# Two reorderings in a fixed instruction order: a group of scan transposes half a panel later, and one weight slab of a query projection ahead of the first attention scores

## The chip, the cores and the metric

The kernel runs on one core of one Trainium2 chip. The metric is the device time of one execution in microseconds (us), taken as the median of the runs of a kernel. TensorE is called PE in the rows (PEld is its weight load), VectorE is DVE, ScalarE is ACT, GpSimd is POOL and SyncE, which issues the weight transfers, is SP.

## What the reference computes

Two model blocks run one after the other on one sequence of 512 tokens of width 1024, all in 32-bit floats. The first block has a Mamba-2 scan branch and a dilated-window attention branch beside each other, then a gated feed-forward part. The second block has a layer of differential attention and a layer of forgetting attention, each followed by a gated feed-forward part with a short convolution.

Two places matter here. In the scan branch, 2048 channels are cut into 4 groups of 512 and the 512 tokens into 4 chunks of 128. For each group and chunk the kernel computes `y`, multiplies it by `silu(z)`, normalizes it over the group's 512 channels and multiplies by a gain; `y @ w_ssm_out` then mixes all channels:

```
y = ssd_chunked(xs, dt, A, Bm, Cm) + d_skip[:, None] * xs
y = y.reshape(b, S, SSM_D_INNER) * silu(z)
yg = yg * rsqrt(mean(yg * yg, axis=-1) + EPS)      # per group of 512 channels
y_ssm = (yg * ssm_norm) @ w_ssm_out
```

In forgetting attention the scores of a query tile get a decay that comes from a running sum `c` over the tokens, and the first softmax can't start before `c` is known in the right layout:

```
logits = einsum('bqhd,bkhd->bhqk', q, k) + (c[:, :, q0:k_end, None] - c[:, :, None, :k_end])
```

## The kernel before, in words

Every weight matrix streams through SBUF in **slabs** of 256 rows by 256 columns (256 KB). SP fetches a slab into one of 8 raw buffers (L566), POOL splits it into a high and a low part in one of 4 split buffers (L620 and L622), and PE multiplies with both parts, three matmuls for each product (L656 for outputs with tokens on the partitions, L672 for outputs with channels on the partitions). A **panel** is 256 output columns; with 1024 input rows it is 4 slabs, and `half` is two of them. SP may fetch again into a raw buffer once POOL has split its slab, and POOL may overwrite a split buffer once PE has used it (`slab_done`, L617).

All engines run one written-out order. For the scan it is the list `SCAN` (L133 to L159), which PE, ACT and DVE each walk through, taking the tokens that concern them; the order of a token in the list is thus its place in the queue of all three engines. A slab token is PE's alone. Group `_g` has the units `_u = 4 * _g` to `_u + 3`, one for each chunk. For groups 1 to 3 the lines L145 and L146 hold what the change touches. Their tokens:

- `half(_z, panel, n)`: half a panel of the gate projection z, on PE.
- `("xt", u)`: PE transposes a tile of the scan input into a PSUM bank (L872), ACT copies it to SBUF (L1235). Tiles `_u` and `_u + 3` use bank 0 of the PSUM tensor AUX, tiles `_u + 1` and `_u + 2` use bank 3 (`xt_bank`).
- `("Cp", u)`: PE makes the 4 transposes of unit u's normalized output `yn` into bank 0 (L907). ACT copies the bank to the high part `yT_hi` (L1267), DVE subtracts that from the bank to get the low part `yT_lo` (L1727) and with it counts the bank as read.
- `("sil", ("xs", g), 1)`: ACT's silu of two convolved tiles (L1177), which xt tiles `_u + 2` and `_u + 3` transpose. DVE's convolution taps (L1579) come before it.
- `("G", g)`: PE transposes the group's B matrix into bank 1 (L878), DVE copies it.
- `("N", u)`: DVE normalizes unit u's output into one of three `yn` buffers (L1723). A `Cp` waits for it.
- `("epi", z, panel)`: ACT's silu of the gate panel, 4 instructions (L1222). `("ev", ...)`: DVE counts that panel as evicted.
- `("A", u)` and `("D", u)`: products for unit u on PE (L882) and DVE; the decay matrix on ACT (L1242).

Bank 0 is shared: every use of it waits until the use before it has been read. `USE0` (L161) numbers the uses in the order of `SCAN`, and PE waits for the count:

```
elif kind == "Cp":
    pe.wait_ge(yn_ready, u + 1)
    wait(pe, aux0_read, USE0[tok])
```

For units `_u - 2` and `_u - 1` of the group before, the two `Cp` come in group `_g`: `Cp(_u - 2)` follows `xt(_u + 1)` and `Cp(_u - 1)` follows `xt(_u + 2)`.

The two attention layers of the second block walk through `order2` (L237 to L287), again one list for PE, ACT and DVE. Tokens: `S` scores on PE (L998, and the mask at L1001), `M` adds the bias, takes the maximum on DVE (L2082, L2085) and then the exponential on ACT (L1410), `D` the reciprocal of the sum, `T` transposes of the probabilities (L1042), `V` products with the values (L1054), and `slab` weight slabs of the next head pair's projections that PE runs in between. In forgetting attention (`names[0]` is `"q3"`), `M` also waits for the decay rows `negc`. They come by a way of several steps: PE sums up `c` (L1087), ACT copies it to SBUF (L1465), a transfer takes it to DRAM, and once that has landed a second one spreads it over 128 partitions (`load_negc`, L1441). The second scores `S(1)` wait until `M(0)` has read the first scores (`sc_ready`, L995). In the first pair the list begins with `S(0)`, `M(0)`, `D(0)`, `M(1)`, then the two slabs in `lead`, then `S(1)` and `T(0)`.

Of the kernel before, what the change touches and what calls it, by code (L numbers as in the profile page):

```python
# [17 lines left out]
D = 1024  # L18
# [103 lines left out]
def half(key, panel, n):  # L122

    return ("mm", key, panel, 2 * n, 2 * n + 2)
# [8 lines left out]
SCAN = []  # L133
for _g in range(NG):
    _u = 4 * _g
    _z, _so, _xs = ("z", _g), ("so", _g - 1), ("xs", _g + 1)
    _gates = [("epi", _z, 0)], [("ev", _z, 0)], [("epi", _z, 1)], [("ev", _z, 1)]
    if _g == 0:
        SCAN += [("mm", _z, 0, 0, 1), ("xt", 0), ("mm", _z, 0, 1, 2), ("xt", 1), ("sil", ("xs", 0), 1), half(_z, 0, 1), ("xt", 2), ("G", 0)] + _gates[0] + [("D", 0)]
        SCAN += [half(_z, 1, 0), ("xt", 3), ("A", 0), ("D", 1)] + _gates[1] + [half(_z, 1, 1)] + _gates[2] + [("A", 1)] + _gates[3]  # L140
        SCAN += [half(_xs, 0, 0), ("D", 2), ("Bp", 0), half(_xs, 0, 1), ("A", 2), ("N", 0), ("D", 3), ("Bp", 1)]
        SCAN += [half(_xs, 1, 0), ("A", 3), ("N", 1), ("Cp", 0), ("Bp", 2), ("epi", _xs, 0)]
        SCAN += [half(_xs, 1, 1), ("Cp", 1), ("N", 2), ("sil", _xs, 0), ("Bp", 3), ("epi", _xs, 1)]
        continue
    SCAN += [half(_z, 0, 0), ("xt", _u), half(_z, 0, 1), ("xt", _u + 1), ("Cp", _u - 2), ("sil", ("xs", _g), 1), ("G", _g), ("N", _u - 1)]  # L145
    SCAN += _gates[0] + [half(_z, 1, 0), ("xt", _u + 2), ("Cp", _u - 1)] + _gates[1] + [("A", _u), ("D", _u), half(_z, 1, 1), ("xt", _u + 3)]  # L146
    SCAN += _gates[2] + _gates[3] + [("mm", _so, 0), ("A", _u + 1), ("D", _u + 1), ("epi", _so, 0), ("mm", _so, 1), ("Bp", _u), ("epi", _so, 1)]
    SCAN += [("mm", _so, 2), ("N", _u), ("A", _u + 2), ("D", _u + 2), ("epi", _so, 2), ("mm", _so, 3), ("Bp", _u + 1), ("epi", _so, 3)]
    if _g < NG - 1:
        SCAN += [half(_xs, 0, 0), ("Cp", _u), ("N", _u + 1), ("A", _u + 3), ("D", _u + 3), half(_xs, 0, 1), ("Bp", _u + 2), ("Cp", _u + 1)]  # L150
        SCAN += [("epi", _xs, 0), ("sil", _xs, 0), half(_xs, 1, 0), ("N", _u + 2), half(_xs, 1, 1), ("Bp", _u + 3), ("epi", _xs, 1)]
    else:
        SCAN += [half(_va, 0, 0), ("Cp", _u), ("N", _u + 1), ("A", _u + 3), ("D", _u + 3), half(_va, 0, 1), ("Bp", _u + 2), ("Cp", _u + 1)]
        SCAN += [half(_vb, 0, 0), ("N", _u + 2), ("Bp", _u + 3), ("epi", _va, 0), ("mm", _vb, 0, 2, 3), ("Cp", _u + 2), ("N", _u + 3)]
        SCAN += [("mm", _vb, 0, 3, 4), ("epi", _vb, 0), half(_vc, 0, 0), ("Cp", _u + 3), half(_vc, 0, 1), ("epi", _vc, 0)]
# [81 lines left out]
def order2(names):  # L237

    project = "awo" if names[0] == "q2" else "bwo"
    out = [("S", 0), ("M", 0), ("D", 0)]
    late = []
    for j in range(PAIRS):
        fill = [("slab", (n, j + 1), 0, h) for n in names for h in range(4)] if j < PAIRS - 1 else []
        if j == 0:
            lead, fill = fill[:2], fill[2:]  # L250
        for n in range(9 - 2 * (j == 0), len(fill) + 3, 2):
            fill.insert(n, None)
        if j == PAIRS - 1:

            fill = [None] * 2 + [("slab", project, n, k) for k in range(3) for n in range(2)]
        for u in range(8 * j, 8 * j + 8):
            if u < 31:
                out.append(("M", u + 1))

            out += (lead + [("S", 1)]) * (u == 0) + [("W", u - 1)] * (u > 0 and names[0] == "q3") + [("T", u)]  # L260
            if u < 30:
                out.append(("S", u + 2))
            out += [("W", u - 1)] * (u > 0 and names[0] != "q3")
            if u % NB == 2 and u > NB and names[0] == "q2":
                out.append(("Z", (u - 5) // NB))
            if u > 24:
                out.append(("L", u - 25))
            if u < 31:
                out.append(("D", u + 1))
            out += late  # L270
            late = []
            done = (u - 5) // NB
            if u % NB == 1 and u > NB and names[0] == "q2":
                out.append(("Y", done))
            for part in ("V", "X"):
                if part == "X" and u % NB == 2 and u > NB and names[0] == "q2":
                    out.append(("X", done))
                if fill and (j < PAIRS - 1 or part == "X"):
                    t = fill.pop(0)
                    out += [t] * (t is not None)  # L280
                    if t is not None and t[1] != project and t[3] == len(K1024) - 1:
                        late = [("epi", t[1], t[2])]
                if part == "V":
                    out += [("X", done)] * (u % NB == 2 and u > NB and names[0] == "q3") + [("V", u)]
            if u in range(24, 31):
                out.append(("O", u - 24))
    return out + [("W", 31)] + [("Y", 7), ("Z", 7)] * (names[0] == "q2") + [("X", 7), ("O", 7), ("L", 7)]  # L287
# [4 lines left out]
def build(nc, I, out):  # L292
    ctx = ExitStack()
    with ctx:
# [339 lines left out]
        def _(pe):  # L634
# [349 lines left out]
            def attention(names, fox):  # L984
# [19 lines left out]

                tiles = 8 * fox
                for tok in order2(names):
                    kind, u = tok[0], tok[1]
                    if kind == "slab":
# [94 lines left out]
        def _(act):  # L1103
# [290 lines left out]

            def softmax_units(names, fox):
                for tok in order2(names):
                    kind, u = tok[0], tok[1]
                    if kind in ("slab", "epi"):
# [80 lines left out]
        def _(dve):  # L1479
# [576 lines left out]

            def softmax_units(names, fox):
                for tok in order2(names):
                    kind, u = tok[0], tok[1]
                    if kind == "slab":  # L2060
# [153 lines left out]
```

## Time and profile before

| what | value |
|---|---|
| median of 3 runs | 2497.06 us (2496.49 to 2499.13) |
| the profiled execution's own time | 2494.16 us |
| its span in the profile | 2492.3 us |
| PE busy | 2451.5 us, 98% of the span |
| DVE, ACT, POOL busy | 54%, 30%, 65% |
| mean granted TensorE clock | 0.996 of full speed |

The span is what the profiler saw from the first to the last instruction; the execution's own time is 1.86 us longer. Matmuls are pipelined and the end of one is modelled, so a row's length is longer than the step from one start to the next; steps are read from starts.

In the rows, a timeline row gives start, length, engine, line, operation, and in square brackets the idle time of that engine just before and what ended it. Consecutive instructions of one kind are merged ("x4").

### The profile page before, as it was taken

How to read it: one execution, taken by the hardware profiler on the slowest of the kernel's cores; microseconds unless marked ns; L12 is line 12 of the kernel's file. 1: busy time of each engine (PE TensorE's matmuls, PEld its weight loads, DVE VectorE, ACT ScalarE, POOL GpSimd, SP SyncE). 2: the span in 40 equal slices, each digit the busy share in tenths (PEclk: the TensorE clock that was granted, in tenths of full speed). 3: DMA queues.
4: the chain of work that ended last, by engine and by line, in shares of the span. 5: the costliest groups of instructions: out<-in, count | busy, mean ns of one | idle time of the engine just before them, and what ended most of it. 6: DMA issues, size and time to landing. Idle time of an engine off the chain costs nothing.

```text
span 2492.3 us, 38543 instructions
## 1 busy us (share of the span) xinstructions
PE 2451.5 (98%) x13516; PEld 2001.4 (80%) x13516; DVE 1334.3 (54%) x1984; ACT 743.1 (30%) x1361; POOL 1615.4 (65%) x1548
## 2 busy tenths in 40 slices
PE   9999999999999999999999899999999999999998
PEld 7888888888778888887878688888877777888886
DVE  8777775535226333311555569884173345788812
ACT  3564552011232211101344434331032233343300
POOL 8756565755557777766544468887673435888864
PEclk9999999999999999999999999999999999999999
DMA  5433434332323333333322133333232222333321
GB/s 162 125 90 109 111 106 142 99 80 82 85 79 116 101 96 95 96 95 91 110 61 64 51 85 97 96 98 93 77 92 79 77 64 65 97 97 97 97 93 59
DMA packets 238100, 231.18 MB, mean 93 GB/s; under 512 B 16064, under 2 KB 230592, under 8 KB 237976
## 3 DMA queue, kind: packets, MB, share of 16 engines
q1 hardware_dynamic: 214528, 206.82, 28.5%
q10 hardware_dynamic: 23448, 22.61, 3.2%
q8 instruction: 89, 1.46, 0.2%
q14 instruction: 35, 0.29, 0.0%
HBM read 225.06 MB, written 4.84 MB: 92 GB/s over the span
## 4 chain that ended last, share of the span: by engine, by line
PE 70%; DVE 2%; ACT 1%; issue 0%; DMA 0%; SPq 0%; DVEq 0%; ACTq 0%
PE PS L672 42%; PE PS L663 5%; PE PS L664 5%; PE PS L667 5%; PE PS L656 4%; PE PS L747 3%; PE AUX L998 2%; PE AUX L1042 1%; PE AUX L1054 1%; PE AUX L1059 1%; DVE XT L1983 0%; PE AUX L775 0%; PE AUX L781 0%; PE AUX L1019 0%; PE AUX L1001 0%
## 5 line engine op out<-in xcount | busy, mean ns | idle before, releaser
L622 POOL TENSOR_TENSOR wlo<-raw,whi 128x512 fp32r<-128x512 f32 x772 | 1064.5, 1379 | 64.4
L620 POOL TENSOR_SCALAR whi<-raw 128x512 fp32r<-128x512 f32 x772 | 552.9, 716 | 785.7 <-issue 424.8
L672 PE MATMUL PS<-opA_hi,whi 128*128 128x512 f32 x1312 | 524.1, 400 | 1.1 <-DVE cu L1570 0.8
L672 PE MATMUL PS<-opA_hi,wlo 128*128 128x512 f32 x1312 | 511.8, 390 | 0.0
L672 PE MATMUL PS<-opA_lo,whi 128*128 128x512 f32 x1312 | 511.2, 390 | 0.0
L672 PEld LDWEIGHTS PS<-opA_hi,whi 128*128 128x128 f32 x1312 | 246.4, 188 | 60.2 <-issue 7.5
L672 PEld LDWEIGHTS PS<-opA_hi,wlo 128*128 128x128 f32 x1312 | 246.3, 188 | 52.7
L672 PEld LDWEIGHTS PS<-opA_lo,whi 128*128 128x128 f32 x1312 | 246.6, 188 | 49.6 <-issue 1.2
L2008 DVE SCALAR_TENSOR_TENSOR facc<-fu,vec,facc 128x512 f32<-128x512 f32 x176 | 217.3, 1293 | 15.6 <-ACT facc L1382 15.6
L663 PE MATMUL PS<-opA_hi,whi 128*128 128x512 f32 x560 | 221.1, 395 | 1.6 <-DVE XT L1875 0.8
L664 PE MATMUL PS<-opA_hi,wlo 128*128 128x512 f32 x560 | 218.3, 390 | 0.0
L656 PE MATMUL PS<-whi,opA_hi 128*128 128x256 f32 x704 | 206.4, 293 | 1.2 <-DVE v L1770 1.2
L656 PE MATMUL PS<-whi,opA_lo 128*128 128x256 f32 x704 | 199.2, 283 | 0.0
L656 PE MATMUL PS<-wlo,opA_hi 128*128 128x256 f32 x704 | 199.1, 283 | 0.0
L672 PE MATMUL PS<-hid_hi,wlo 128*128 128x512 f32 x480 | 189.6, 395 | 0.0
L672 PE MATMUL PS<-hid_hi,whi 128*128 128x512 f32 x480 | 189.6, 395 | 0.0
L672 PE MATMUL PS<-hid_lo,whi 128*128 128x512 f32 x480 | 189.6, 395 | 0.0
L667 PE MATMUL PS<-opA_lo,whi 128*128 128x512 f32 x560 | 172.6, 389 | 0.0
L656 PEld LDWEIGHTS PS<-whi,opA_hi 128*128 128x128 f32 x704 | 135.0, 192 | 9.1 <-issue 5.3
L656 PEld LDWEIGHTS PS<-whi,opA_lo 128*128 128x128 f32 x704 | 135.2, 192 | 1.4 <-issue 1.2
L656 PEld LDWEIGHTS PS<-wlo,opA_hi 128*128 128x128 f32 x704 | 134.9, 192 | 0.0
L1963 DVE COPY branch<-PS 128x512 f32<-128x512 f32 x32 | 21.0, 687 | 211.1 <-PE PS L672 145.4
(321 smaller groups left out, 3762.4 us busy)
## 6 DMA issues: line engine op xcount, KB each, us to landing
raw<-in_w_in_dram SPq DMA_DIRECT2D x184, 256.0 KB, 2.8
raw<-in_ffn_w_in_dram SPq DMA_DIRECT2D x176, 256.0 KB, 2.8
raw<-in_ffn_w_out_dram SPq DMA_DIRECT2D x88, 256.0 KB, 2.6
raw<-in_a_w_qkv_dram SPq DMA_DIRECT2D x48, 256.0 KB, 2.7
raw<-in_w_ffn_gate_dram SPq DMA_DIRECT2D x44, 256.0 KB, 2.7
raw<-in_w_ffn_up_dram SPq DMA_DIRECT2D x44, 256.0 KB, 2.8
raw<-in_w_ffn_down_dram SPq DMA_DIRECT2D x44, 256.0 KB, 2.6
acs_row<-acs_dram ACTq DMA_DIRECT2D x16, 512.0 KB, 5.7
```

The lines of the kernel that those rows point to most:

```text
L620: nc.gpsimd.tensor_scalar(whi[slot][:], raw[raw_slot][:], 1.0, 1.0, ALU.mult, ALU.mult).then_inc(w_high, 1)
L622: nc.gpsimd.tensor_tensor(wlo[slot][:], raw[raw_slot][:], whi[slot][:].bitcast(F32), ALU.subtract).then_inc(slab_split, 1)
L656: last = nc.tensor.matmul(psum_tm(key, panel)[:, t, :], a, b[:, c, :], start=t % 2 == 0 and k + n == 0, stop=k == total - 1 and n == 2, sk ...
L663: nc.tensor.matmul(psum_fm(key, panel, m), ah, hi[:, k, :], start=k == 0, stop=False)
L664: nc.tensor.matmul(psum_fm(key, panel, m), al, hi[:, k, :], start=False, stop=False)
L667: last = nc.tensor.matmul(psum_fm(key, panel, m), wh[:, c, m * P:(m + 1) * P], lo[:, k, :], start=False, stop=k == total - 1)
L672: last = nc.tensor.matmul(psum_fm(key, panel, m), a, b[:, k, :], start=k + n == 0, stop=k == total - 1 and n == 2)
L747: last = nc.tensor.matmul(psum_fm(key, panel, m), a, b[:, n0, :], start=n0 + n == 0, stop=n0 == SLAB * nk - 1 and n == 2)
L998: last = nc.tensor.matmul(AUX[:, e, 0:width], q2[j % 2][rows, hh, q0:q0 + P], k2[j % 2][rows, hh, 0:width], start=True, stop=True)
L1042: last = nc.tensor.transpose(AUX[:, bank, (b0 + b) * P:(b0 + b + 1) * P], src, ident[:])
L1054: last = nc.tensor.matmul(AUX[q, 3, e * 64:e * 64 + 64], pT[:, e, b, q], v2[j % 2][:, b, hh * P + e * 64:hh * P + e * 64 + 64], start=b == ...
L2008: V.scalar_tensor_tensor(facc[:, j, :], fu[:, j, tap:tap + S], col("ffn_conv_w_2", 132 * l + 44 * tap + FT * half + m + 2 * i), facc[:, j, ...
```

## The change

In groups 1 to 3 of the scan the token `Cp(_u - 2)` goes from behind `xt(_u + 1)` to behind the next half panel, directly ahead of `xt(_u + 2)` and `Cp(_u - 1)`. As all three engines walk through the list, ACT's and DVE's shares of it move too: on ACT behind the `sil` and the gate's `epi`, on DVE behind `G` and `N`. In `order2`, for forgetting attention alone, the first of the two slabs in `lead` (the query projection of the next head pair) goes to the front of the list, ahead of `S(0)`; the other stays ahead of `S(1)`. No instruction is added or taken away.

```diff
@@ -142,8 +142,8 @@
-    SCAN += [half(_z, 0, 0), ("xt", _u), half(_z, 0, 1), ("xt", _u + 1), ("Cp", _u - 2), ("sil", ("xs", _g), 1), ("G", _g), ("N", _u - 1)]
-    SCAN += _gates[0] + [half(_z, 1, 0), ("xt", _u + 2), ("Cp", _u - 1)] + _gates[1] + [("A", _u), ("D", _u), half(_z, 1, 1), ("xt", _u + 3)]
+    SCAN += [half(_z, 0, 0), ("xt", _u), half(_z, 0, 1), ("xt", _u + 1), ("sil", ("xs", _g), 1), ("G", _g), ("N", _u - 1)]
+    SCAN += _gates[0] + [half(_z, 1, 0), ("Cp", _u - 2), ("xt", _u + 2), ("Cp", _u - 1)] + _gates[1] + [("A", _u), ("D", _u), half(_z, 1, 1), ("xt", _u + 3)]
@@ -248,6 +248,8 @@
         if j == 0:
             lead, fill = fill[:2], fill[2:]
+            if names[0] == "q3":
+                out.insert(0, lead.pop(0))
```

## Rows read from the trace of the kernel before

**Rows 1.** The page's first part: busy time, share of the span, instructions.

```profile
PE 2451.5 (98%) x13516; PEld 2001.4 (80%) x13516; DVE 1334.3 (54%) x1984; ACT 743.1 (30%) x1361; POOL 1615.4 (65%) x1548
```

**Rows 2.** Who waited for whom, PE, 160 to 420 us: total, times, longest.

```profile
PE AUX L907 <- ACT xs_tok L1235: 3.9, 3, 2.3
```

**Rows 3.** Timeline of PE in group 1 of the scan.

```profile
160.76 0.60 PE L872 MATMUL AUX<-ident,xsf 128*128 128x128 f32 x4
163.70 1.09 PE L907 MATMUL AUX<-ident,yn 128*128 128x128 f32 x4 [2.34 <-ACT xs_tok L1235]
164.58 1.06 PE L878 MATMUL AUX<-ident,bcf 128*128 128x128 f32 x4
...
172.74 0.39 PE L882 MATMUL AUX<-bcf 128*128 128x128 f32 x2
```

**Rows 4.** Windows: length, PE, PEld, DVE, ACT, POOL busy, clock, DMA.

```profile
163.00:164.00 1.00, 0.30 (x2) 0.33 (x3) 1.00 (x2) 1.00 (x3) 0.09 (x1) 0.78 0.01 3
164.00:165.00 1.00, 1.00 (x6) 1.00 (x5) 1.00 (x3) 0.22 (x2) 0.00 (x0) 0.50 0.63 205
...
166.00:167.00 1.00, 1.00 (x7) 1.00 (x6) 1.00 (x3) 0.99 (x2) 0.00 (x0) 0.52 0.08 16
```

**Rows 5.** Timeline of ACT in group 1.

```profile
162.98 1.06 ACT L1235 ACTIVATE xs_tok<-AUX 128x512 f32<-128x512 f32 x2
...
166.73 1.15 ACT L1177 ACTIVATE xsf<-cacc 128x512 f32<-128x512 f32 x2
167.79 1.55 ACT L1222 ACTIVATE zbuf<-PS,rstd_col 128x256 f32<-128x256 f32 x4
172.50 0.60 ACT L1235 ACTIVATE xs_tok<-AUX 128x512 f32<-128x512 f32 x1 [3.16 <-PE AUX L872]
172.99 0.60 ACT L1267 ACTIVATE yT_hi<-AUX 128x512 fp32r<-128x512 f32 x1
```

**Rows 6.** Timeline of DVE in group 1.

```profile
162.41 4.54 DVE L1579 SCALAR_TENSOR_TENSOR cacc<-cu,vec,cacc 128x512 f32<-128x512 f32 x6 [1.69 <-ACT cacc L1167]
...
173.62 0.69 DVE L1727 TENSOR_TENSOR yT_lo<-AUX,yT_hi 128x512 fp32r<-128x512 f32 x1 [4.62 <-ACT yT_hi L1267]
```

**Rows 7.** Timeline of PE in group 2.

```profile
247.04 0.60 PE L872 MATMUL AUX<-ident,xsf 128*128 128x128 f32 x4
248.42 0.63 PE L907 MATMUL AUX<-ident,yn 128*128 128x128 f32 x4 [0.78 <-ACT xs_tok L1235]
248.88 0.60 PE L878 MATMUL AUX<-ident,bcf 128*128 128x128 f32 x4
...
255.07 0.60 PE L872 MATMUL AUX<-ident,xsf 128*128 128x128 f32 x4
255.51 0.60 PE L907 MATMUL AUX<-ident,yn 128*128 128x128 f32 x4
255.95 0.39 PE L882 MATMUL AUX<-bcf 128*128 128x128 f32 x2
```

**Rows 8.** Timeline of ACT in group 2: the gate's silu.

```profile
253.13 1.55 ACT L1222 ACTIVATE zbuf<-PS,rstd_col 128x256 f32<-128x256 f32 x4
```

**Rows 9.** Another gap of PE, in the dilated attention, and the window behind it.

```profile
637.93 0.46 PE L959 MATMUL AUX<-v,probT 128*128 128x128 f32 x2 [1.83 <-DMA vr<-v_nat]
...
638.00:639.00 1.00, 1.00 (x19) 0.68 (x19) 0.00 (x0) 0.00 (x0) 0.26 (x1) 1.00 1.09 320
```

**Rows 10.** Timeline at the start of forgetting attention: PE, DVE, ACT's queue, POOL, SP.

```profile
1863.36 0.49 PE L998 MATMUL AUX<-k,q 64*128 64x128 f32 x4
...
1871.23 0.70 PE L998 MATMUL AUX<-k,q 64*128 64x256 f32 x4 [1.50 <-DVE bstat L2082]
...
1870.66 0.29 DVE L2082 CUSTOM_DVE_ANT_0 sc<-AUX,negc 128x128 f32<-128x128 f32 x1 [7.46 <-DMA negc<-c_dram]
...
1866.56 0.83 ACTq L1110 DMA_DIRECT2D negc<-c_dram  x2
...
1867.12 0.62 POOL L620 TENSOR_SCALAR whi<-raw 128x512 fp32r<-128x512 f32 x1 [3.16 <-PE PS L672]
...
1869.15 16.05 SPq L566 DMA_DIRECT2D raw<-in_b_w_q_dram  x4
...
1870.00:1870.50 0.50, 0.00 (x0) 0.00 (x0) 0.00 (x0) 0.00 (x0) 0.50 (x1) 1.00 0.98 401
```

## The prediction, made before the change was built

> **What bounds the kernel now.** I read the busy shares first. PE is busy for 2451.5 of 2492.3 us [rows 1], so a microsecond that PE loses or gains anywhere reaches the end, unless a wait further on takes it back. All that this change can be worth lies in PE's gaps. The list of waits comes next, cut to the scan: there PE waited at the transposes of `Cp` three times, 3.9 us in all, and the longest is 2.3 us [rows 2]. The timelines show where. In group 1 the gap of 2.34 us stands ahead of the first `Cp` of the group, and what ended it is ACT's copy of an xt tile [rows 3]; in group 2 it is 0.78 us at the same place [rows 7]. 3.9 less 2.3 leaves two of 0.8, so group 3 repeats group 2. The reason is bank 0: `xt(_u)` filled it, and ACT copied it out only at 162.98 [rows 5], behind a convolution. The gap in group 1 has a second price. The granted clock of PE falls to the lower level, 1.2 GHz, as PE resumes: 0.78 in the window from 163, 0.50 for two windows, 0.52 in the window from 166 [rows 4]. Counting 0.44 + 2 + 0.96, that is 3.4 us at half speed, which costs 1.7 us.
>
> **The scan, step by step.** *What is removed.* With `Cp(_u - 2)` gone from this place, PE goes from `xt(_u + 1)` straight to `G`, whose bank 1 was read long before, and to the half panel. The gaps of 2.34, 0.78 and 0.78 us go, and with the first one the cause of the slow stretch. In group 1 `xt(_u + 1)` starts at 160.76 and four transposes step 0.44 us (255.51 to 255.95, [rows 7]), so `G` starts at 161.20. From `G` to `xt(_u + 2)` at full clock is 255.07 - 248.88 = 6.19 us [rows 7], so PE reaches the moved `Cp(_u - 2)` at 167.39, ends it at 167.83, and `xt(_u + 2)` has been issued at 168.27 (its modelled end 0.16 later, 168.43). The half panel, its slabs and their buffers come earlier by the same few us; SP and POOL ran ahead there, and no instruction of them is in the moved step.
>
> *What takes its place.* `Cp(_u - 1)` stands one xt behind `Cp(_u - 2)` now, and both use bank 0. It must wait until DVE has made `yT_lo` from the first one. Before, half a panel (6.19 us of matmuls) lay between them and hid that; now only the 0.44 us of `xt(_u + 2)` does. On ACT the copy `yT_hi` is queued behind the two silus and the four gate silus. In group 1 the second silu needs the last of six taps, over at 166.95 [rows 6]; before it began at about 167.26 (166.73 + 1.15 - 0.62, half the pair's time being a bit over 0.6; [rows 5]), so the gate silus can end some 0.25 us sooner than their 169.34, at 169.1. From there: consecutive ACT copies step 0.49 for a length of 0.60 (172.50 to 172.99, [rows 5]), so `yT_hi` ends 0.50 after the gate silus do; DVE starts 0.03 later and takes 0.69 [rows 6]; PE follows its releaser after 0.13 (the first copy ends at about 163.57, PE starts at 163.70, [rows 3, 5]); the four transposes take 0.44. Together 1.79 us from the end of the gate silus to `A(_u)`.
>
> - Group 1: 169.1 + 1.79 = 170.9 in place of 172.74 [rows 3]: 1.84 us gained. PE stands idle from 168.43 to 170.45, about 2.0 us.
> - Group 2: the gate silus end at 253.13 + 1.55 = 254.68 [rows 8]. They wait for DVE's taps, not for PE, so they don't move. `A(_u)` starts at 256.47 in place of 255.95 [rows 7]: 0.52 us lost, though 0.78 was removed. By the same steps as in group 1 (`xt(_u + 1)` at 247.04, [rows 7], `xt(_u + 2)` over at 254.71, the second `Cp` at 256.03) the new gap is 1.3 us.
> - Group 3 repeats group 2: 0.52 us lost.
>
> Behind the waiting `Cp(_u - 1)` on PE stand `A(_u)`, half a panel and `xt(_u + 3)`; DVE's next products and ACT's decay matrix wait for these, so they shift along with PE. No gap of PE in the scan comes from them now, and I let the shift carry on to the end. The sum for the scan is -1.84 + 0.52 + 0.52 = -0.80 us.
>
> Its bounds: were ACT free when the moved `Cp` ends, only 0.06 + 0.60 + 0.03 + 0.69 + 0.13 us would follow (0.06 is a step to an idle ACT, taken like DVE's 0.03 and rounded up), and group 1 would gain 2.8, groups 2 and 3 lose 0.27 each: -2.3. On the other side the new gap in group 1 may slow the clock as the old one did: +1.7. I take no fall, because the gap of 1.83 us in the dilated attention is the nearest to 2.0 and the clock behind it is 1.00 [rows 9]; 2.34 did bring it down [rows 4].
>
> **Forgetting attention.** The first scores start at 1863.36 and the second at 1871.23; between them lie the first scores' own 0.49 us, the two slabs and a gap of 1.50 [rows 10], so a slab is (7.87 - 0.49 - 1.50) / 2 = 2.9 us of PE. Moved, it starts where `S(0)` started, and `S(0)` comes 2.9 us later, at about 1866.3. Who waits for `S(0)`? DVE's first `M`, and this one was released at 1870.66 by the transfer of `negc` after 7.46 us of idle [rows 10]. The scores are still 4 us early, so that cover holds. `S(1)` waits for `M(0)`, the work of PE ahead of it is the same two slabs and one score, and the gap of 1.50 us stays. PE's wait for the evicted q ahead of `S(0)` is next to nothing. Direct gain: 0.
>
> One thing moves behind it: the slab's split buffer comes free earlier by the scores that no longer stand ahead of the slab, about 0.5 us, so POOL's split at 1867.12 and SP's fetch at 1869.15 come earlier too [rows 10], into the time in which `negc` is still moving (both transfers issued from 1866.56, DMA share 0.98 at 1870; [rows 10]). Bounds: 0, if `negc` keeps its pace, and +0.5, if the fetch pushes it back by all of the shift. I take 0: before, too, a fetch was under way when `negc` landed.
>
> The Trainium skill (DMA: Bandwidth & Descriptors, Queues, rings and completion order) says that each DMA engine takes turns between its queues, a packet from each. By that rule an estimate for the delay is half of the shift, 0.25 us, against the change, and the sum would be -0.55 in place of -0.8. The trace fits the rule in so far as the engines are full there (0.98), but it doesn't show whose packets waited.
>
> **The sum.** -0.80 + 0 = -0.8 us. The profiled execution has a span of 2492.3 and a time of 2494.16; it would become 2491.5 and 2493.4. It lies 2.90 below the median of the three runs, so the median goes from 2497.06 to 2496.3. That is 0.03%; about 0.2%, 5.0 us, is what a measurement of this kernel can tell from no change.
>
> **The rivals.** *The old gap goes and none takes its place.* Then 3.9 us of waits and 1.7 us of slow clock are won: -5.6, 2491.5. For it speaks that all these are PE's own losses. Against it: the order of bank 0 is a count that PE waits for, and the two steps of ACT and DVE alone take 0.60 + 0.69 us [rows 5, 6] against 0.44 of cover. Chance 0.05.
>
> *The clock falls behind the new gaps.* Place: the `Cp(_u - 1)` of each group. Price 1.7 us each time, as behind the old gap [rows 4]. In group 1 alone that makes -0.8 + 1.7 = +0.9, 2498.0; in all three +4.3, 2501.4, slower than before. It decides from the point at which a gap brings the clock down, which lies between 1.83 [rows 9] and 2.34 us [rows 3] by these rows: the forecast's 2.0 is between them, its 1.3 below. Chance 0.16 for group 1, 0.06 for all three. The Trainium skill (Perfetto Trace Analysis, Matmul Optimizations) says that the matmul engine scales with its use and wants its matmuls back to back, which speaks for this rival; the 0.50 in group 1 agrees, the 1.00 behind the 1.83 us gap doesn't.
>
> *The slab fills the gap ahead of `S(1)`.* That is what its place suggests: 1.5 us more, -2.3, 2494.8. The releaser of `M(0)`, a transfer that the slab doesn't touch, speaks against it. Chance 0.03.
>
> **How the numbers follow.** The forecast keeps 0.70: 2496.3. The range starts at the bound of -2.3 less the 0.57 by which the lowest run lies under the median, 2494.2, and ends at the clock's fall in group 1 (+0.9) with the 0.5 of the fetch and the 2.07 by which the highest run lies over the median, 2500.5. Outside are the first rival and most of the clock's fall in three groups. Faster by over 0.2%: 0.05 for the first rival and a little for something unseen, 0.06. Slower by over 0.2%: the clock in all three groups with the fetch is at +4.8, at the edge; 0.06 with something unseen. Within: 0.88.
>
> **What the profile after would show.** In the list of waits no PE wait at L907 for ACT's `xs_tok`, but three for DVE's `yT_lo` (L1727), about 2.0, 1.3 and 1.3 us, each at the second `Cp`. A clock of 1.00 in group 1 from `G` on. From `xt(_u + 1)` to `A(_u)` 10.1 us in group 1 (before 12.0), and 9.4 in group 2 (before 8.9). `S(0)` 2.9 us later behind `c`, `M(0)` still released by `negc`, and a gap of about 1.5 ahead of `S(1)`. I am wrong if PE passes the second `Cp` without a wait, if a clock of 0.50 stands behind it, or if a gap that has nothing to do with these places moves by more than 1 us.

## The result, and the profile after

The changed kernel takes 2503.65 us (median of 19 runs, 2497.93 to 2507.22) against 2496.75 us for the kernel before (19 runs, 2493.64 to 2499.13): a ratio of 1.0027, with an interval of 1.0021 to 1.0033. It is slower by 0.27%, more than a measurement of this kernel needs to tell it from no change, and its median lies above the predicted range (2494.2 to 2500.5). The prediction gave "slower by over 0.2%" a chance of 0.06. The profiled execution took 2500.57 us, with a span of 2498.8 us. In every kernel below with line numbers of the changed one, a line is the old one plus 2 (L907 is L909, L1579 is L1581).

The first part of the page of the changed kernel answers to [rows 1]: PE's work is the same within 2 us, so the time went into gaps and into the clock.

```profile
PE 2453.0 (98%) x13516; PEld 2001.5 (80%) x13516; DVE 1342.3 (54%) x1984; ACT 742.7 (30%) x1361; POOL 1613.7 (65%) x1548
```

The waits of PE in the changed kernel, 160 to 420 us (total, times, longest), answer to [rows 2]. The wait for ACT's copy is gone, as forecast. In its place stand three waits for DVE, forecast as 2.0 + 1.3 + 1.3 = 4.6 us and measured as 8.3, and a small one for a convolved tile, ahead of `xt(_u + 2)` in group 1. Before, these waits were 3.9 us in all; now they are 8.3 + 0.4 = 8.7: 4.8 us more.

```profile
PE AUX L909 <- DVE yT_lo L1729: 8.3, 3, 2.8
...
PE AUX L874 <- ACT xsf L1179: 0.4, 1, 0.4
```

The timeline of PE in group 2 of the changed kernel answers to [rows 7]. From `xt(_u + 1)` to `A(_u)` it was 255.95 - 247.04 = 8.91 us and is now 257.48 - 246.59 = 10.89. The gap stands where it was forecast, at the second `Cp`, but it is 2.77 us, not 1.3.

```profile
246.59 0.60 PE L874 MATMUL AUX<-ident,xsf 128*128 128x128 f32 x4
247.03 0.60 PE L880 MATMUL AUX<-ident,bcf 128*128 128x128 f32 x4
...
253.22 0.60 PE L909 MATMUL AUX<-ident,yn 128*128 128x128 f32 x4
253.65 0.60 PE L874 MATMUL AUX<-ident,xsf 128*128 128x128 f32 x4
...
257.02 0.63 PE L909 MATMUL AUX<-ident,yn 128*128 128x128 f32 x4 [2.77 <-DVE yT_lo L1729]
257.48 0.39 PE L884 MATMUL AUX<-bcf 128*128 128x128 f32 x2
```

ACT's timeline there answers to [rows 8]: the gate silus were to end at 254.68 and end at 254.12 + 1.55 = 255.67, although the group began 0.45 us earlier. They stand behind a silu that waited for DVE's taps.

```profile
251.88 0.63 ACT L1179 ACTIVATE xsf<-cacc 128x512 f32<-128x512 f32 x1 [2.27 <-DVE cacc L1581]
253.58 0.63 ACT L1179 ACTIVATE xsf<-cacc 128x512 f32<-128x512 f32 x1 [1.07 <-DVE cacc L1581]
254.12 1.55 ACT L1224 ACTIVATE zbuf<-PS,rstd_col 128x256 f32<-128x256 f32 x4
```

DVE's timeline shows why. First the kernel before, then the changed one, six taps in group 2: 5.44 us became 6.87, 1.43 longer, with the same instructions on the same tiles. The normalization `yn` behind them went from 1.24 to 1.83.

```profile
247.12 5.44 DVE L1579 SCALAR_TENSOR_TENSOR cacc<-cu,vec,cacc 128x512 f32<-128x512 f32 x6 [1.69 <-ACT cacc L1167]
...
253.86 1.24 DVE L1723 SCALAR_TENSOR_TENSOR yn<-yb,ystat,gain 128x512 f32<-128x512 f32 x1
```

```profile
246.67 6.87 DVE L1581 SCALAR_TENSOR_TENSOR cacc<-cu,vec,cacc 128x512 f32<-128x512 f32 x6 [1.69 <-ACT cacc L1169]
...
254.25 1.83 DVE L1725 SCALAR_TENSOR_TENSOR yn<-yb,ystat,gain 128x512 f32<-128x512 f32 x1
```

And POOL's timeline shows what ran beside them, again before and after. Before, POOL split one slab during the taps and started on the next only at 252.55, as they ended. Now PE goes straight into the half panel, and POOL starts the next slab at 250.69, in the middle of the taps. Measured from `xt(_u + 1)` that is 4.10 us in place of 5.51, or 1.41 sooner; PE's half panel begins with `G` 0.44 us behind `xt(_u + 1)` in place of 1.84, which is 1.40 sooner. POOL follows PE, then, although the row itself names no releaser.

```profile
247.40 0.95 POOL L620 TENSOR_SCALAR whi<-raw 128x512 fp32r<-128x512 f32 x1 [0.88 <-PE PS L656]
248.43 1.59 POOL L622 TENSOR_TENSOR wlo<-raw,whi 128x512 fp32r<-128x512 f32 x1
252.55 0.63 POOL L620 TENSOR_SCALAR whi<-raw 128x512 fp32r<-128x512 f32 x1 [2.52 <-issue]
```

```profile
246.95 0.95 POOL L622 TENSOR_SCALAR whi<-raw 128x512 fp32r<-128x512 f32 x1 [0.88 <-PE PS L658]
247.98 1.61 POOL L624 TENSOR_TENSOR wlo<-raw,whi 128x512 fp32r<-128x512 f32 x1
250.69 0.62 POOL L622 TENSOR_SCALAR whi<-raw 128x512 fp32r<-128x512 f32 x1 [1.10 <-issue]
251.39 1.60 POOL L624 TENSOR_TENSOR wlo<-raw,whi 128x512 fp32r<-128x512 f32 x1
```

Group 1 is alike, with one slab fewer on each side. Before, POOL split nothing between 163.09 and 169.33, and the six taps took 4.54 us [rows 6]; in the changed kernel one slab falls into them, and they take 5.96:

```profile
162.39 5.96 DVE L1581 SCALAR_TENSOR_TENSOR cacc<-cu,vec,cacc 128x512 f32<-128x512 f32 x6 [1.70 <-ACT cacc L1169]
```

```profile
164.84 0.62 POOL L622 TENSOR_SCALAR whi<-raw 128x512 fp32r<-128x512 f32 x1 [1.74 <-issue]
165.54 1.60 POOL L624 TENSOR_TENSOR wlo<-raw,whi 128x512 fp32r<-128x512 f32 x1
```

So one more slab beside the taps goes with 1.42 us more in group 1 and 1.43 in group 2. That is an association in time; whether POOL is the cause is put to the test by two of the experiments.

In forgetting attention the scores `S(0)` moved behind the slab as forecast, and `M(0)` is still released by `negc`. First the transposes `T(0)` of the kernel before, then the rows of DVE and PE of the changed one:

```profile
1872.97 0.41 PE L1042 MATMUL AUX<-ident,sc 128*128 128x128 f32 x2 [0.82 <-ACT sc L1410]
```

```profile
1874.02 0.29 DVE L2084 CUSTOM_DVE_ANT_0 sc<-AUX,negc 128x128 f32<-128x128 f32 x1 [7.39 <-DMA negc<-c_dram]
```

```profile
1869.79 0.49 PE L1000 MATMUL AUX<-k,q 64*128 64x128 f32 x4
...
1874.59 0.70 PE L1000 MATMUL AUX<-k,q 64*128 64x256 f32 x4 [1.25 <-DVE bstat L2084]
...
1876.58 0.41 PE L1044 MATMUL AUX<-ident,sc 128*128 128x128 f32 x2 [1.07 <-ACT sc L1412]
```

The gap ahead of `S(1)` went from 1.50 [rows 10] to 1.25, and the next one, ahead of the transposes `T(0)`, from 0.82 to 1.07. The sum of the two is 2.32 us both times.

**A measure without the clock.** The trace keeps each stretch at the lower level of the clock, called a fall here. Ahead of the kernel's last 20 us a fall lasts 3.4 us or twice that in all these profiles, and 3.4 us at half speed costs 1.7. Such falls number 3 before (one behind the gap in group 1) and 4 after (a double one counts as two). Span times mean clock leaves them out: 2492.3 x 0.99571 = 2481.7 us before and 2498.8 x 0.99510 = 2486.5 after, 4.8 us more. That is as much as the waits above grew by. The same product is given for the experiments as their *full-speed span*. One thing distorts it. From PE's last weight product to the end it is 17.4 to 17.7 us in all nine profiles, so a slow clock in that stretch costs next to nothing, and the product takes it off even so. The lower level holds there for 10.8 to 11.1 us in seven of them, but for 8.1 in the scan alone and 8.4 in the lighter POOL without the change. Measured to PE's last weight product alone, with 1.7 us off for each fall, the changed kernel is 4.9 us above the kernel before; the full-speed spans of the scan alone and of the lighter POOL without the change turn out some 1.1 us too high beside the others.

### The profile page after: what moved, and what is told of

Read it like the earlier page. It is cut to its first block, busy times and chain, and to the rows that moved or that the text cites. A ratio compares the mean times of both kernels' runs of the same rounds, so it can differ in the third digit from the quotient of the medians.

```text
span 2498.8 us, 38543 instructions
## 1 busy us (share of the span) xinstructions
PE 2453.0 (98%) x13516; PEld 2001.5 (80%) x13516; DVE 1342.3 (54%) x1984; ACT 742.7 (30%) x1361; POOL 1613.7 (65%) x1548
## 4 chain that ended last, share of the span: by engine, by line
PE 70%; DVE 2%; ACT 1%; issue 0%; DMA 0%; SPq 0%; DVEq 0%; ACTq 0%
PE PS L674 42%; PE PS L665 5%; PE PS L666 5%; PE PS L669 5%; PE PS L658 4%; PE PS L749 3%; PE AUX L1000 2%; PE AUX L1044 1%; PE AUX L1056 1%; PE AUX L1061 1%; PE AUX L777 1%; DVE XT L1985 0%; PE AUX L783 0%; PE AUX L1021 0%; PE AUX L1003 0%
```

## The experiments

The runs of the kernel before that the experiments share have a median of 2495.93 us (31 runs) for the first four and 2495.11 us (27 runs) for the last three.

**The scan alone.** The edit of `SCAN`, without the one of `order2`.

```diff
-    SCAN += [..., ("xt", _u + 1), ("Cp", _u - 2), ("sil", ("xs", _g), 1), ("G", _g), ("N", _u - 1)]
-    SCAN += _gates[0] + [half(_z, 1, 0), ("xt", _u + 2), ("Cp", _u - 1)] + ...
+    SCAN += [..., ("xt", _u + 1), ("sil", ("xs", _g), 1), ("G", _g), ("N", _u - 1)]
+    SCAN += _gates[0] + [half(_z, 1, 0), ("Cp", _u - 2), ("xt", _u + 2), ("Cp", _u - 1)] + ...
```

> Only the scan's part of the change. Theory A (the scan's new wait is the whole loss: 2.77 us of idle at the second Cp of each group, 3.5 us by the end of the scan, and the shift then brings the clock down more often further on): time as with the whole change, +5 to +8 us over the kernel before. Theory B (the slab ahead of the first scores has a price of its own, seen as a second stretch at half clock behind the first scores): +3.5 us only, and no second stretch at half clock around 1880. Both expect the three gaps of 2.77 us at L907 and taps of 6 to 6.9 us for six.

Measured: 2501.27 us (9 runs), ratio 1.0024, interval 1.0014 to 1.0034. The list of waits repeats that of the whole change:

```profile
PE AUX L907 <- DVE yT_lo L1727: 8.3, 3, 2.8
```

Its full-speed span is 2501.8 x 0.99429 = 2487.5, 5.8 above the kernel before, or 4.7 when measured to PE's last weight product. The loss is the scan's. The second theory gave the slab a second stretch at half clock behind the first scores of forgetting attention. That stretch is missing here and present in the slab alone, but the pure delay below has it too, and moves no slab. In this profile the clock did fall behind the gaps of groups 1 and 2. The windows behind the gap of group 1 (length, PE, PEld, DVE, ACT, POOL, clock, DMA share, GB/s):

```profile
172.00:173.00 1.00, 1.00 (x10) 1.00 (x9) 0.00 (x0) 0.58 (x2) 0.00 (x0) 0.83 0.27 93
173.00:174.00 1.00, 1.00 (x7) 1.00 (x7) 0.69 (x1) 1.00 (x5) 0.00 (x0) 0.50 0.00 0
```

**The slab alone.** The edit of `order2`, without the one of `SCAN`.

```diff
             lead, fill = fill[:2], fill[2:]
+            if names[0] == "q3":
+                out.insert(0, lead.pop(0))
```

> Only the slab ahead of the first scores of forgetting attention. Theory A (it is hidden by the transfer of negc): 0, within 1 us of the kernel before. Theory B (it has a price of its own): +2 to +4 us, with a longer stretch at half clock behind the first scores. My prediction had 0, at most +0.5.

Measured: 2496.86 us (11 runs), ratio 1.0004, interval 0.9995 to 1.0013: no difference clear of noise. Full-speed span 2493.4 x 0.99509 = 2481.2, 0.5 below the kernel before. The gaps ahead of `S(1)` and `T(0)` are 1.10 and 1.23 us, in sum 2.33, where the scan alone, with no slab moved, has 1.77 and 0.56, also 2.33. The slab shifts a wait from one of them to the other. This kernel has the old scan order, with the old gap of 2.4 us in group 1, and behind it no fall of the clock. (The gap ends in the first of these windows, as the PE share of 0.57 shows.)

```profile
163.00:164.00 1.00, 0.57 (x6) 0.60 (x6) 1.00 (x3) 0.76 (x2) 0.00 (x0) 1.00 0.08 17
164.00:165.00 1.00, 1.00 (x11) 1.00 (x10) 1.00 (x3) 0.89 (x2) 0.00 (x0) 1.00 0.73 240
```

**A pure delay.** The kernel before with 16 dummy matmuls between the scan and the dilated attention, some 3.5 us of PE, no wait and no reordering. It asks whether a shift of everything behind the scan costs more than itself.

```diff
+            pe.wait_ge(masks_ready, 2)
+            pe.wait_ge(aux1_read, len(READ1))
+            pe.wait_ge(state_step, STSTEPS[16])
+            keep_warm(16, 1)
```

> The kernel before with 16 more matmuls of 128x512 in bf16 on TensorE between the scan and the dilated attention: all that follows comes some 3.5 us later, with no idle time added. Theory A (a mere shift changes how often the clock falls further on): +5 to +8 us. Rival (a shift alone does nothing more): +3.2 to +3.8 us.

Measured: 2500.07 us (11 runs), ratio 1.0015, interval 1.0006 to 1.0024, which is 4.1 us, with the added 3.5 inside the interval, and the lower end of the other theory (5 us) too. Its trace has the 16 matmuls with no wait ahead of them, and 3.46 us from their start to the next row's:

```profile
503.69 3.63 PE L775 MATMUL AUX<-mask,ident_bf 128*128 128x512 bf16 x16
507.15 0.27 PE L938 MATMUL AUX<-mask,ident_bf 128*128 128x256 bf16 x1
```

The full-speed span, 2499.9 x 0.99372 = 2484.2, is 2.5 above the kernel before; over all the runs it is 3.3 above (table in the next section). Most of the shift reaches the end, then, and the prediction was right to carry a gain or loss of the scan that far.

**A slab of cover.** The kernel before with the first `Cp` moved as in the change (the first line of the edit is that of the scan alone), but with one slab of the second half panel between it and the second `Cp`.

```diff
-    SCAN += _gates[0] + [half(_z, 1, 0), ("xt", _u + 2), ("Cp", _u - 1)] + _gates[1] + [("A", _u), ("D", _u), half(_z, 1, 1), ("xt", _u + 3)]
+    SCAN += _gates[0] + [half(_z, 1, 0), ("Cp", _u - 2), ("xt", _u + 2)] + _gates[1] + [("mm", _z, 1, 2, 3), ("Cp", _u - 1), ("A", _u), ("D", _u), ("mm", _z, 1, 3, 4), ("xt", _u + 3)]
```

> The first moved Cp stays where the change puts it, the second goes one slab further on, ahead of A; no slab of the second part. Theory A (what costs is that two uses of bank 0 stand 0.44 us apart): the gaps of 2.77 us go, none of over 0.5 us comes in their place, and the scan ends some 5 us earlier than in the kernel before (3.9 us of waits and 1.7 us of slow clock): -4 to -6 us. Rival (the gaps come from the slower taps, wherever the transposes stand): gaps of over 1 us remain at L907 or at L872, and the time stays within 2 us of the kernel before.

Measured: 2492.07 us (11 runs), ratio 0.9983, interval 0.9974 to 0.9992. That is 3.9 us less than the kernel before, a little short of the expected 4 to 6, and it beats both kernels. No wait for `yT_lo` is left in the list; what remains on bank 0 and its neighbours is

```profile
PE AUX L872 <- ACT xsf L1177: 0.4, 1, 0.4
```

0.4 in place of 3.9 us is a gain of 3.5, and the full-speed span, 2489.0 x 0.99575 = 2478.4, is 3.3 below that of the kernel before. In group 1 POOL overlaps the taps here just as in the change (they take 735 to 1776 ns each in the scan alone, 739 to 1774 here), and the wait is gone all the same, so there the cure is the cover and not faster taps. In groups 2 and 3 POOL's second slab comes later in the taps, and six of them take 5.83 us in place of 6.87:

```profile
243.44 5.83 DVE L1579 SCALAR_TENSOR_TENSOR cacc<-cu,vec,cacc 128x512 f32<-128x512 f32 x6 [1.69 <-ACT cacc L1167]
```

So faster taps may have a part there. The cover alone would do: the slab is 2.87 us of PE (`xt(_u + 2)` starts at 250.76, the second `Cp` at 254.07, less 0.44), and the gap to be covered is 2.77.

**A lighter POOL, with the change.** The cause of the longer taps, put to the test: POOL makes the low part of a streamed slab for 32 of its 256 columns only.

```diff
-            def split(s, i):
+            def split(s, i, w=PANEL):
...
-                nc.gpsimd.tensor_tensor(wlo[slot][:], raw[raw_slot][:], whi[slot][:].bitcast(F32), ALU.subtract).then_inc(slab_split, 1)
+                nc.gpsimd.tensor_tensor(wlo[slot][:, :, 0:w], raw[raw_slot][:, :, 0:w], whi[slot][:, :, 0:w].bitcast(F32), ALU.subtract).then_inc(slab_split, 1)
...
-                    split(RAW + s, i)
+                    split(RAW + s, i, 32)
```

> The changed kernel, but GpSimd makes the low part of a streamed slab for only 32 of its 256 columns (the rest of the low part is stale, so that part of the computation is left out); its instruction falls from 1.3 to 1.6 us to about 0.3. PE's work, the order and the waits stay. Theory (GpSimd's splits stretch DVE's taps, the taps hold the gate silus, these hold the second Cp): six taps of the group's second half take 4.5 us or less in groups 1 to 3 (changed kernel 6.0, 6.9, 6.9), and the gaps of PE at the second Cp fall from 2.77 us each to about 2.0, 1.3 and 1.3 or less, that is by 2.5 to 4 us in sum. Rival (something else than GpSimd slows the taps, PE's transposes or ScalarE beside them): taps stay at 6 to 6.9 and the three gaps stay at 2.7 to 2.8.

Measured: the taps of group 2 take 4.53 us, the three gaps 1.07 us each. Of this kernel the waits, the taps, and PE in group 2:

```profile
PE AUX L909 <- DVE yT_lo L1729: 3.2, 3, 1.1
```

```profile
240.49 4.53 DVE L1581 SCALAR_TENSOR_TENSOR cacc<-cu,vec,cacc 128x512 f32<-128x512 f32 x6 [1.69 <-ACT cacc L1169]
```

```profile
244.01 0.60 PE L874 MATMUL AUX<-ident,xsf 128*128 128x128 f32 x4
...
252.74 0.63 PE L909 MATMUL AUX<-ident,yn 128*128 128x128 f32 x4 [1.07 <-DVE yT_lo L1729]
253.21 0.39 PE L884 MATMUL AUX<-bcf 128*128 128x128 f32 x2
```

PE's program and the order are those of the changed kernel; only POOL does less. So POOL's work beside the taps makes them longer, and that lengthens the gaps. In group 2 the lighter POOL does more than shorten the taps, though: it lets DVE run ahead, and they start 3.5 us before `xt(_u + 1)` (240.49 against 244.01), where in the changed kernel they start 0.08 us behind it. So the gaps fall by 1.70 us each, 5.1 in sum, more than the expected 2.5 to 4, and this run doesn't say what part of that is length and what part an early start. The releases in the changed kernel's own rows do: its gate silus follow the last tap, the taps are 1.43 us longer than in the kernel before, and 2.77 - 1.43 = 1.34 is the gap that was forecast. With the taps out of the way, `xt(_u + 1)` to `A(_u)` takes 253.21 - 244.01 = 9.20 us. The prediction's bound for an ACT that is free when the moved `Cp` ends was 8.91 + 0.27 = 9.18.

**The same lighter POOL, without the change.** A control, with the same edit of `split` in the kernel before.

> The kernel before with the same cut (low part of a streamed slab for 32 of 256 columns only, the rest left out). It shows what the cut does without the change. Theory: the gaps of the kernel before at the first Cp (2.3, 0.8, 0.8 us) end with ScalarE's copy behind a convolution, not with taps, so they stay within 0.5 us; time within 5 us of the kernel before; and the light version of the changed kernel is then 0 to 3 us from this one, not 5 to 7 slower. Rival (the loss of the change has nothing to do with GpSimd): the light changed kernel is 5 us or more above this one.

Measured: 2491.15 us (10 runs), ratio 0.9982, interval 0.9973 to 0.9991; the lighter POOL with the change has 2490.22 us (10 runs), ratio 0.9978, interval 0.9969 to 0.9987. One expectation failed. The old gaps at the first `Cp` didn't stay: the list of waits has none of them any more, so they too hung, it seems, on an engine that POOL slows. The change now adds 3.2 us of waits to a scan that has none. At full speed the profiles show a part of it (2488.9 x 0.99577 = 2478.4 with the change, 2489.7 x 0.99490 = 2477.0 without, 1.4 us, or 2.4 when measured to PE's last weight product), and the start of forgetting attention differs too: the gap ahead of `S(1)` is 0.69 us with the change and 2.48 without. Over all the runs the full-speed spans differ by 3.7 us (table in the next section). In the medians it doesn't show at all: the profiles have 3 falls of the clock with the change and 5 without, 3.4 us against the difference. The pair settles the taps and the gaps, not the total.

**A slab of cover and the query slab.** The two together, to see whether the slab adds to the better order.

> The spread scan order (three quarters of a panel between the two Cp) and the slab ahead of the first scores together. Theory (the slab is worth nothing): ratio to the kernel before as with the spread scan alone, 0.9983, so 0.9974 to 0.9994; the way from the sum c to the first transposes stays at 11.2 to 11.5 us. Rival (the slab costs some us of its own by moving a half-clock stretch onto the second scores): 2 to 4 us more than the spread alone, ratio 0.999 to 1.000.

Measured: 2493.89 us (11 runs), ratio 0.9993, interval 0.9984 to 1.0002; from the sum `c` to `T(0)` 11.41 us. The ratio lies inside both expected ranges, so the total doesn't decide. The profile speaks for no effect: full-speed span 2488.8 x 0.99571 = 2478.1 against 2478.4 without the slab, 2478.8 against 2479.0 over all the runs, gaps of 1.10 + 1.23 = 2.33 us at the same two places. The order with a slab of cover, without the query slab, keeps the lowest median of the kernels that leave nothing out.

## Why the prediction was wrong

**What held.** PE's gaps do set the time: most of what is added in or behind the scan reaches the end. The old wait for ACT's `xs_tok` went and a new one for DVE's `yT_lo` came, three times, at the second `Cp`, through the chain that was named (gate silus, `yT_hi`, `yT_lo`). The steps of that chain held too: 1.79 us were counted from the end of the gate silus to `A(_u)`, and in group 2 it is 257.48 - 255.67 = 1.81. The slab was priced at 0, and no cost of it is clear of the noise.

**The step that failed.** It is the sentence "They wait for DVE's taps, not for PE, so they don't move", said of the gate silus of group 2, and its like in group 1, where they were even to end 0.25 us sooner. They do wait for the taps, but the taps do not stand apart from PE: PE's half panel begins 1.40 us earlier, POOL's next split comes 1.41 us earlier with it, into the middle of the taps, and six taps take 1.4 us longer. Measured from `xt(_u + 1)`, `A(_u)` comes 11.55 us later in group 1 (forecast 10.1), 10.89 in group 2 (forecast 9.4), and group 3 repeats group 2. That is 1.4 + 1.5 + 1.5 = 4.4 us more than the sum allowed. The text did say that the slabs and their buffers come earlier, and dropped it because SP and POOL "ran ahead there": it asked whether POOL would be late, not whom POOL would disturb. The lighter POOL, with taps of 4.53 us and gaps of 1.07, shows that POOL is what lengthens them. In group 1, moreover, PE waits 0.44 us ahead of `xt(_u + 2)` for a silu behind the longer taps, where no wait was forecast.

**The second mis-sized term** is the 1.7 us of slow clock behind the old gap, which group 1 was to gain for certain. The same gap stands in the slab alone and in the pure delay, with a clock of 1.00 behind it, so that gain is there in some executions and not in others. With the slow clock out, the kernel before takes 170.95 - 160.48 = 10.47 us from `xt(_u + 1)` to `A(_u)` in group 1 (from the slab alone). Then the scan's sum is (11.55 - 10.47) + (10.89 - 8.91) twice = +5.0 us, against a forecast of -0.8.

**The rivals.** That the clock falls behind the new gaps had the right sign and accounts for the smaller part at most: in the profile of the changed kernel it did not fall behind any of the three, and in that of the scan alone behind two. The loss of 4.8 us is there without it. Behind the gap of group 1 in the changed kernel:

```profile
172.00:173.00 1.00, 1.00 (x11) 1.00 (x10) 0.00 (x0) 0.51 (x2) 0.00 (x0) 1.00 0.35 123
173.00:174.00 1.00, 1.00 (x11) 1.00 (x10) 0.69 (x1) 1.00 (x5) 0.00 (x0) 1.00 0.00 0
```

The first rival, that no gap takes the place of the old one, came true only in the order with a slab of cover. The waits then shrank by 3.5 us, the 3.9 of [rows 2] less 0.4, and the full-speed span by 3.3.

**The rest of the loss, and what stays open.** 4.8 us are accounted for in the profiled executions; the medians differ by 6.9. Each run of the changed kernel and of the experiments, profiled or not, is on record with its span and its mean clock, the clock to three digits (half a unit of the last is 1.2 us in one run). That gives, as means over the runs, the full-speed span and the time lost to the lower level of the clock (at the kernel's end, too, in all of them):

| kernel | runs | full-speed span, us | slow clock, us |
|---|---|---|---|
| before, shared by the first four | 31 | 2482.3 | 12.1 |
| before, shared by the last three | 27 | 2481.7 | 12.1 |
| the change | 19 | 2486.9 | 14.2 |
| the scan alone | 9 | 2486.6 | 13.6 |
| the slab alone | 11 | 2481.8 | 13.2 |
| a pure delay | 11 | 2485.6 | 12.3 |
| a slab of cover | 11 | 2479.0 | 11.1 |
| lighter POOL, with the change | 10 | 2480.5 | 8.2 |
| lighter POOL, without | 10 | 2476.8 | 12.5 |
| a slab of cover and the query slab | 11 | 2478.8 | 12.7 |

So the loss has two parts: 4.6 to 5.2 us at full speed, the waits, and about 2.1 us of slow clock, or about one more fall per execution. A shift alone doesn't bring that second part: the pure delay has 12.3 us of slow clock against 12.1, although its one profile has 6 falls. How often the clock falls behind the new gaps, and whether the query slab adds to it (it goes with 0.6 to 1.6 us more in each of the three pairs, the mean of one kernel being uncertain by 0.4 to 1.2), was not tried.

## What to carry to other kernels

When a change makes the bounding engine run ahead, list what runs ahead with it, and look for each of these whose work it will now overlap: six instructions that wait for nothing new can still take 1.4 us longer. Where two users of one buffer are moved next to each other, count the round trip of the readers between them (here the `yT_hi` copy and the `yT_lo` subtraction, and what stands ahead of them in their queues) and keep that much of the bounding engine's own work in between: one slab more turned a loss of 0.27% into a gain of 0.17%. And when a wait has a chance event behind it, like the clock here, the wait is the gain, and the event is a spread: its mean over many runs says more than one profile.

## What the runs showed of the hardware

**DVE and POOL slow each other, and it depends on the operands.** With the lighter POOL in the kernel before, DVE's busy time falls from 1334.3 us [rows 1] to 1078.4 with the same 1984 instructions:

```profile
PE 2452.4 (99%) x13516; PEld 2002.0 (80%) x13516; DVE 1078.4 (43%) x1984; ACT 743.2 (30%) x1361; POOL 828.2 (33%) x1548
```

The groups of DVE in the feed-forward parts show which ones gain; first the kernel before, then the lighter POOL (busy us, mean ns, idle before):

```profile
L2008 DVE SCALAR_TENSOR_TENSOR facc<-fu,vec,facc 128x512 f32<-128x512 f32 x176 | 217.3, 1293 | 15.6 <-ACT facc L1382 15.6
...
L1998 DVE TENSOR_TENSOR fu<-PS,rstd_bc 128x512 f32<-128x512 f32 x84 | 53.9, 682 | 52.7 <-PE PS L667 52.1
```

```profile
L2008 DVE SCALAR_TENSOR_TENSOR facc<-fu,vec,facc 128x512 f32<-128x512 f32 x176 | 135.6, 831 | 12.2 <-ACT facc L1382 12.2
...
L1998 DVE TENSOR_TENSOR fu<-PS,rstd_bc 128x512 f32<-128x512 f32 x84 | 54.1, 686 | 171.2 <-PE PS L667 110.1 <-PE PS L672 60.9
```

The first reads two tiles in SBUF and falls from 1293 to 831 ns; the second reads one in PSUM and one in SBUF and doesn't move. The taps and `yn` are of the first kind (two tiles in SBUF), `yT_lo` of the second, and it takes 0.69 us in every kernel here. POOL pays too: its low part takes 1.30 us alone and 1.60 beside the taps of group 2. Taken one by one, the taps show how. Two of the six in group 2 of the changed kernel begin while a low part runs (247.98 to 249.59 and 251.39 to 252.99, rows above):

```profile
248.36 1.78 DVE L1581 SCALAR_TENSOR_TENSOR cacc<-cu,vec,cacc 128x512 f32<-128x512 f32 x1
```

```profile
251.77 1.78 DVE L1581 SCALAR_TENSOR_TENSOR cacc<-cu,vec,cacc 128x512 f32<-128x512 f32 x1
```

They end at 250.14 and 253.55, each 0.55 to 0.56 us behind the low part, as if they had stood until it was over; a tap with nothing beside it takes 0.74. The Trainium skill (SBUF — State Buffer, Who interferes with whom and Summary: rules for kernel authors) says that a VectorE instruction with two SBUF inputs contends with a GpSimd instruction that reads SBUF, and that the one that comes second waits for the other to finish. The rows agree, as to which instructions suffer and as to the waiting.

**A gap of one length lowers the clock in some executions and not in others.** Of nine gaps of 2.3 to 2.8 us at these places in the profiles of the kernel before, the changed one, the scan alone, the slab alone and the pure delay, three had a clock of 0.50 behind them (one of 2.34 us, two of 2.77 us) and six had 1.00. The prediction looked for a length at which the clock falls, between 1.83 and 2.34 us [rows 3, 9]. By these rows length alone doesn't decide it. Nor does 1.83 bound it from below: the kernel before has a fall at the start of forgetting attention, behind gaps of 1.50 [rows 10] and 0.82 us. And the gap of [rows 9], 1.99 us long in the pure delay, has a fall behind it there. A window of the first fall, and one of the second:

```profile
1874.00:1875.00 1.00, 1.00 (x4) 0.31 (x4) 0.00 (x0) 1.00 (x5) 0.00 (x0) 0.50 0.09 30
```

```profile
643.00:644.00 1.00, 1.00 (x4) 0.71 (x4) 0.00 (x0) 0.00 (x0) 0.00 (x0) 0.50 1.04 311
```
